# Moving the FFN's split activations next to the mixers' split activations in SBUF

## The diff under test

The two tensors are allocated earlier. Tensors are laid out in the order of their allocation, and all those ahead of `conv_h` are multiples of 2048 bytes a partition. `conv_h` has 2 x 288 x 4 = 2304 bytes and `xa` 2 x 272 x 4 = 2176, so `ff_hi` began 4480 bytes behind the end of `y_lo` (384 modulo 2048) and now begins at it. `ff_hi` and `ff_lo` have 4096 bytes each; `conv_h` and `xa` move up by 8192 bytes, and everything behind stays where it was.

```diff
         y_hi = sb("y_hi", [P, 10, S], F32R)
         y_lo = sb("y_lo", [P, 10, S], F32R)
+        ff_hi = sb("ff_hi", [P, 2, 2, S], F32R)
+        ff_lo = sb("ff_lo", [P, 2, 2, S], F32R)
         conv_h = sb("conv_h", [P, 2, 32 + S])
         xa = sb("xa", [P, 2, PAD + S])
-        ff_hi = sb("ff_hi", [P, 2, 2, S], F32R)
-        ff_lo = sb("ff_lo", [P, 2, 2, S], F32R)
         yd_f = sb("yd_f", [P, 2, S])
```

## The program it belongs to

```
for l in range(2):
    xn = rms_norm(x, norm_mix_g[l])
    xa, q, k, v, zc, xd = split(xn @ w_in[l])
    ya, yb = pool_mixer(xa), moba_attention(rope(q), rope(k), v)
    yc, yd = spatial_gating(gelu(zc)), conv_module(xd)
    gates = sigmoid(xn @ w_gate[l] + b_gate[l])
    merged = g0 * (ya @ w_proj_a) + g1 * (yb @ w_proj_b) + g2 * (yc @ w_proj_c) + g3 * (yd @ w_proj_d)
    x = x + merged @ w_o[l]
    gu = rms_norm(x, norm_ffn_g[l]) @ w_ffn_in[l]
    x = x + (silu(gu[:, :2816]) * gu[:, 2816:]) @ w_ffn_out[l]
return rms_norm(x, final_norm_g)
```

## Baseline

| what | value |
|---|---|
| median of three runs | 824.46 us |
| span of the profiled execution (its own time is listed only as its span) | 823.8 us |
| TensorE busy, share of the span | 814.7 us, 99% |
| VectorE | 615.2 us, 75% |
| ScalarE | 459.1 us, 56% |
| chain that ended last | PE 96%, DMA 2%, DVE 1% |
| granted TensorE clock | 9 tenths or more in all 40 slices |

### Profiler output for the unedited kernel

One profiled execution on the slowest core, in us unless ns is written; L12 is line 12 of the kernel. 1 busy time (PEld: TensorE's weight loads), 2 busy tenths in 40 slices (PEclk: granted clock), 3 DMA queues, 4 the chain that ended last, 5 costly groups with the idle time before them and its releaser, 6 DMA issues.

```text
span 823.8 us, 12686 instructions
## 1 busy us (share of the span) xinstructions
PE 814.7 (99%) x4930; PEld 718.2 (87%) x4930; DVE 615.2 (75%) x741; ACT 459.1 (56%) x628; POOL 149.6 (18%) x145
## 2 busy tenths in 40 slices
PE   8999999999999999999999999999999999999997
PEld 8999887888989999999999988878899888888885
DVE  5899898877786667666787899988687667565664
ACT  6656687534564454444565577855355554445544
POOL 2407753083000000000000385513300000000000
PEclk9999999999999999999999999999999999999999
DMA  9985555567545564655568564555645465645451
GB/s 285 274 262 183 169 173 197 202 194 217 189 151 166 195 204 165 223 172 194 164 204 256 168 216 159 188 191 171 213 160 173 154 204 167 224 169 200 157 179 51
DMA packets 103740, 156.15 MB, mean 190 GB/s; under 512 B 4096, under 2 KB 69170, under 8 KB 103696
## 3 DMA queue, kind: packets, MB, share of 16 engines
q1 hardware_dynamic: 102224, 153.50, 56.3%
q0 software_dynamic: 1296, 1.79, 0.8%
q10 hardware_dynamic: 176, 0.27, 0.1%
HBM read 152.39 MB, written 1.05 MB: 186 GB/s over the span
## 4 chain that ended last, share of the span: by engine, by line
PE 96%; DMA 2%; DVE 1%; issue 1%; ACT 0%; SPq 0%; DVEq 0%; ACTq 0%
PE bank L1089 20%; PE bank L1091 10%; PE bank L1034 8%; PE bank L1036 8%; PE bank L1035 8%; PE bank L977 7%; PE bank L979 7%; PE bank L978 7%; PE bank L1066 5%; PE bank L1064 5%; PE bank L1065 5%; DMA raw<-in_w_in 1%; DMA gates<-in_x 1%; PE bank L1169 1%; PE bank L1190 1%
## 5 line engine op out<-in xcount | busy, mean ns | idle before, releaser
L1436 DVE TENSOR_TENSOR w_lo<-raw,w_hi 128x2048 fp32r<-128x2048 f32 x135 | 313.7, 2324 | 132.8 <-ACT w_hi L647 132.1
L647 ACT ACTIVATE w_hi<-raw 128x2048 fp32r<-128x2048 f32 (+3 forms) x146 | 264.2, 1816 | 129.6 <-PE bank L1036 56.6
L1089 PE MATMUL bank<-act,w_hi 128*128 128x512 f32 x704 | 247.8, 396 | 0.0
L1091 PE MATMUL bank<-act,w_lo 128*128 128x256 f32 x704 | 197.0, 280 | 0.0
L1089 PEld LDWEIGHTS bank<-act,w_hi 128*128 128x128 f32 x704 | 132.0, 188 | 30.3
L1091 PEld LDWEIGHTS bank<-act,w_lo 128*128 128x128 f32 x704 | 132.9, 189 | 0.4
L1034 PE MATMUL bank<-w_hi,act 128*128 128x512 f32 x288 | 114.4, 397 | 0.0
L1036 PE MATMUL bank<-w_hi,act 128*128 128x512 f32 x288 | 112.3, 390 | 0.0
L1035 PE MATMUL bank<-w_lo,act 128*128 128x512 f32 x288 | 112.1, 389 | 0.0
L647 ACT ACTIVATE qk<-bank 128x256 f32<-128x256 f32 (+1 forms) x96 | 37.5, 394 | 76.5 <-PE bank L1091 76.3
L977 PE MATMUL bank<-act,w_hi 128*128 128x256 f32 x256 | 73.1, 286 | 0.4 <-DVE w_lo L1779 0.4
(11 more groups left out here) (245 smaller groups left out, 1449.6 us busy)
## 6 DMA issues: line engine op xcount, KB each, us to landing
raw<-in_w_ffn_in SPq DMA_DIRECT2D x44, 1024.0 KB, 5.1
raw<-in_w_gate SPq DMA_DIRECT2D x32, 1024.0 KB, 5.5
raw<-in_w_ffn_out SPq DMA_DIRECT2D x22, 1024.0 KB, 4.9
raw<-in_w_in SPq DMA_DIRECT2D x18, 1024.0 KB, 6.0
raw<-in_w_o SPq DMA_DIRECT2D x8, 1024.0 KB, 5.1
raw<-in_w_proj_b SPq DMA_DIRECT2D x4, 1024.0 KB, 4.9
raw<-in_w_in SPq DMA_DIRECT2D x12, 256.0 KB, 6.9
gates<-qk SPq DMA_DIRECT2D x32, 64.0 KB, 4.8
```

The lines of the kernel that those rows point to most:

```text
L647: return nc.scalar.activation(o, i, ACT.Copy)
L1089: nc.tensor.matmul(bank[b + f], hi[:, k, fs], act2[:, k, :, :].rearrange("p h s -> p (h s)"), start=(k == 0), stop=False, skip_group_check ...
L1091: last = nc.tensor.matmul(main(b)[:, f, :], lo[:, k, fs], act_hi[:, k, :], start=False, stop=(k == KT - 1), skip_group_check=True)
L1436: V.tensor_tensor(w_lo[slot][:, :], raw[slot][:, :], w_hi[slot][:, :].bitcast(F32), ALU.subtract)\
```

## Timing with the edit

Run time stayed within half a per cent, up by 0.3%.

The kernel became slower: 826.38 us against 823.92 us (8 runs each), ratio 1.003, interval 1.0021 to 1.0039, so 1.7 to 3.2 us. The forecast was 823.7 us, between 822.5 and 824.9.

A forecast was written before the change was run, and what follows sets the result against it. TensorE was taken to bound the kernel throughout, busy in 99% of the span. The terms -1.45 + 0.7 summed to about -0.75 us, giving 823.7 us, 8 times in 10 between 822.5 and 824.9.

The forecast's parts named there:

- only the pace of the matmuls that read `ff` can change: Whole kernel: no instruction or byte is removed, so only matmuls reading ff change pace; nothing expected on ScalarE and VectorE.
- The offset as the lever: Matmuls reading ff: moving ff from 384 to 0 modulo 2048, y's offset, changes their pace; 5.5 ns read as offset, not contention.
- Stationary operand, layer 1: Layer 1, ff stationary against 512 moving columns: 232.2 ns falls to y's 226.7 over 264 matmuls, 1.45 us to win.
- Streamed operand, layer 0: Layer 0, ff moving with 256 columns: 118.7 ns rises towards y's 120.0 over 528 matmuls, 0.7 us lost; less sure.
- The strongest way to slower: Layer 1's stationary pace comes from FFN-stage traffic and stays; the moving side alone loses its 0.7 us, giving 825.2 us.

## Afterwards

### Why the prediction was wrong

The main cause of the loss: with `ff` at 0 modulo 2048 the FFN's gate and up matmuls, which do not read `ff`, run at 353 ns for two matmuls of 512 + 256 columns where many ran at 347. That costs 1.57 us in layer 0 and 0.74 us in layer 1, 2.31 us together; with 0.60 us more and 0.84 us less in the output units (the matmuls that do read `ff`) the traces give 2.07 us, and the medians rose by 2.46 us (interval 1.7 to 3.2).

**The step that failed** was the claim that only the pace of the matmuls that read `ff` can change. The gate and up units thus stood in the sum at nothing; they lost 2.31 us. The trace of before spoke against it. A gate unit and the up unit behind it (a pair, 2 x 32 matmuls), with the same instructions and addresses in each step, took 11.10 us in one step of layer 1 and 11.29 in the next. I took one pace for granted and did not read these units. In layer 0 the pace is a state of TensorE's stream, one that a unit enters in and carries on:

- In a gate unit with `ff` at 0 and the first four matmuls reordered (512, 512, 256, 256 columns instead of 512, 256, 512, 256), the other 28 changed from 353 to 347 ns for 512 + 256 columns, at unchanged addresses.
- With only the gate unit's head reordered, the up unit behind it, untouched, was fast too: 11.10 us a pair in layer 0, and 823.2 us in all with `ff` still at 0.
- With the up unit's head reordered as well, the up unit fell back from 5.55 to 5.65 us, and the kernel took 824.84 us.
- With `ff` at 0 in its old place and every matmul in its old order, one pair of layer 0 ran at 11.10 us among eight at 11.31.
- The trace of before has the switch itself: in the second of its ten pairs of layer 0, at the head of the up unit, two starts lay 281 ns apart instead of 230. The gate unit ahead of it ran at 347 ns, the up unit behind the gap at 353, and so did the whole next pair.

This rules out, for layer 0, that offset 0 forces the slow pace by an address conflict or by traffic beside it. For layer 1 less is shown. Three reorderings left its pairs slow, all but one unit: with three matmuls of 512 and then three of 256 columns at the head of the gate unit, the up unit of the first pair took 5.55 us (5.65 in the other traces). So offset 0 does not forbid the fast pace there either, but what sets it is not shown; the alternation of before has the period of the two `ff` buffers, which take turns.

**The offset as the lever** was right. With the offset changed in the old place the kernel took 826.02 us; with the new place at the old offset it took 824.13 us, no different from before.

**Stationary operand, layer 1** (forecast: 264 matmuls at 226.7 instead of 232.2 ns, 1.45 us to win). The pace came out at 226.7 ns, but the win was 0.84 us. The term was too large because an output unit behind a gate and up pair needs time to settle: in the first unit the first 5 distances between starts, in the nine behind it the first 10, lie between 224 and 241 ns. At 226.7 ns throughout, 24 matmuls would take 5.44 us; these ten units took 5.47 to 5.50. The starts of the unit at 673.61 us of after lie apart by, in ns:

```
241 237 234 235 225 230 236 229 232 231 227 226 227 227 226 227 ...
```

The last unit, from which I read the pace, follows another output unit and is the steady case; the other ten each follow a gate and up pair.

**Streamed operand, layer 0** (forecast: 528 matmuls 1.3 ns slower, 0.7 us to lose). It lost 0.60 us, 118.7 to 119.8 ns. Its size was right, but the slower pace is not a matter of the offset alone. In the trace of before, one output unit of layer 0, behind a slow pair, took 5.76 us, 120.0 ns a matmul, with `ff` at 384:

```profile
285.30 0.28 PE L977 MATMUL bank<-ff_hi,w_hi 128*128 128x256 f32 x1
...
291.06 0.39 PE L1089 MATMUL bank<-act,w_hi 128*128 128x512 f32 x1
```

With the new place at the old offset one unit did so too. With `ff` at 0 all of them took 5.75 to 5.76 us, behind fast pairs as well. The two terms together came to 0.24 us won, where the forecast had 0.75.

**The strongest way to slower** was named as the stationary gain failing to appear, 825.2 us. It did appear, in part; the time was slower through units that the forecast had left out.

The Trainium skill, "SBUF — State Buffer", section "Who interferes with whom", gives TensorE two independent read ports and names the shared port pair of VectorE and GpSimd as the only source of contention. A reader would take from it that an operand's start address changes nothing, though the section does not speak of start addresses. This case's runs do not bear that out: with `ff` at 0 instead of 384 modulo 2048, and that alone changed, the stationary pace moved from 232.2 to 226.7 ns. The measurement decides.

What stays open is why offset 0 leaves the stream in a timing from which the gate unit becomes slow, and whether other offsets than 0 and 384 do it.

### What to carry to other kernels

When TensorE runs without a gap, a change in the timing of one block of matmuls can change the pace of the next block, so read the pace of every block by its starts, and look for blocks of the same instructions with two durations before calling any of them unaffected. A pace taken from a long steady stretch is not to be multiplied by all matmuls of short units: their first ten or so may not have it. To find the price of a moved tensor, try offset and place apart with unused tensors.

### What the runs showed of the hardware

A row of 512- and 256-column matmuls with a new stationary operand each keeps one of two paces, 347 or 353 ns for 512 + 256 columns, in a pattern that repeats. The starts lie apart, in ns, in a pair of layer 1 before (fast) and one after (slow):

```
fast: 113 232 118 231 112 233 117 231 | 113 232 118 231 ...
slow: 113 233 117 241 120 236 | 113 233 117 241 120 236 ...
```

The fast pace has more than one pattern: in layer 0 of before the starts lie 117 230 116 230 117 230 apart. In the pairs that were followed start by start, a pattern held once it had set in, while VectorE and ScalarE split weights beside it; what ended it was another unit's head or a gap such as the one of 281 ns. The granted clock is no part of it: it is 1.00, the upper level of 2.4 GHz, at either pace. Windows view of TensorE in a fast pair of before and in a slow one of after (us, busy us and count, granted clock, DMA share, GB/s):

```profile
342.00:344.00 2.00, 2.00 (x13) 1.00 0.00 0
...
342.00:344.00 2.00, 2.00 (x14) 1.00 0.00 0
```

The Trainium skill, "TensorE: Matmul & The Clock Gate", section "Back-to-back issue gap", gives a gap by the number of columns for a matmul taken alone: 518 cycles for 512 and 262 for 256. At 2.4 GHz that makes 325 ns for both, an estimate from that page. It says that in a stream weight load and matmul together set the spacing. Here, with a weight load before each, the two took 347 or 353 ns, and in layer 0 what ran ahead of them decided which.
